# GpSimd's residual multiplications and additions held until later weight additions of the feed-forward are done

### Which function is being tuned?

```python
x = layer_norm(ALPHA * x + mixed, ln1_g[l], ln1_b[l])
ff = jnp.square(jax.nn.relu(x @ w_up[l])) @ w_down[l]
x = layer_norm(ALPHA * x + ff, ln2_g[l], ln2_b[l])
```

### Which lines change?

POOL gets two more waits in each layer. The multiplications wait until `t_ready` has reached 4 x 4 of the layer, that is for the four steps of `weight_sums(3)`, the weight additions of the fourth unit; the additions wait for 4 x 6, the end of `weight_sums(5)`, those of the sixth. Everything else stays as it is.

```diff
                 pool.wait_ge(sx_ready, 4 * (l + 1))
+                pool.wait_ge(t_ready, 4 * (FFN_UNITS * l + 4))
                 for t in range(TT):
                     pool.wait_ge(back_low_full, TT * l + t + 1)
                     pool.wait_ge(back_high_full, TT * l + t + 1)
                     pool.tensor_tensor(ytok[:, t, :, :], ytok[:, t, :, :], norm_rows[:, 0, :, :], ALU.mult).then_inc(xaff_ready, 1)
+                pool.wait_ge(t_ready, 4 * (FFN_UNITS * l + 6))
                 for t in range(TT):
                     pool.wait_ge(xaff_ready, 4 * l + t + 1)
                     pool.tensor_tensor(ytok[:, t, :, :], ytok[:, t, :, :], norm_rows[:, 1, :, :], ALU.add).then_inc(xaff_ready, 1)
```

### What did one profiled run look like?

One profiled execution on the slowest core, in us unless ns is written; L12 is line 12 of the kernel. 1 busy time (PEld: TensorE's weight loads), 2 busy tenths in 40 slices (PEclk: granted clock), 3 DMA queues, 4 the chain that ended last, 5 costly groups with the idle time before them and its releaser, 6 DMA issues.

```text
span 1305.7 us, 34027 instructions
## 1 busy us (share of the span) xinstructions
PE 1290.9 (99%) x15139; PEld 1145.4 (88%) x15139; DVE 941.4 (72%) x1602; ACT 424.2 (32%) x928; POOL 176.8 (14%) x164
## 2 busy tenths in 40 slices
PE   8999999999999999999999999999999999999998
PEld 7975899988898589998877889999999986999986
DVE  4985797656688479868781779897888845866753
ACT  2254333321225433432054424545742103100101
POOL 3100322020000032204125010003200100011100
PEclk9999999999999999999999999999999999999999
DMA  9632567577433256757639897335645554645550
GB/s 327 202 129 97 194 228 286 201 265 249 152 140 129 97 194 237 279 205 267 238 94 245 163 262 191 131 118 191 211 132 186 174 192 130 194 152 175 179 177 33
DMA packets 132930, 243.16 MB, mean 186 GB/s; under 512 B 7238, under 2 KB 37726, under 8 KB 132274
## 3 DMA queue, kind: packets, MB, share of 16 engines
q1 hardware_dynamic: 122506, 218.00, 49.0%
q0 software_dynamic: 9872, 22.80, 7.3%
q10 hardware_dynamic: 407, 0.20, 0.1%
HBM read 231.49 MB, written 6.34 MB: 182 GB/s over the span
## 4 chain that ended last, share of the span: by engine, by line
PE 85%; DVE 9%; DMA 3%; issue 1%; ACT 1%; POOL 1%; SPq 0%; DVEq 0%
PE acc L2191 53%; PE scr L2191 16%; PE pvw L2191 8%; DVE mid L1509 2%; DMA ring<-in_w_up 1%; PE scr L2801 1%; PE ptb L2305 1%; DMA ring<-in_w_mem_kv 1%; PE scr L2296 1%; PE ptb L2191 1%; DVE ring L1341 1%; PE pvw L2811 1%; PE pvw L2315 1%; DVE ring L1281 1%; DVE work L1343 1%
## 5 line engine op out<-in xcount | busy, mean ns | idle before, releaser
L2191 PE MATMUL acc<-y,ring 128*64 128x128 f32 (+1 forms) x2048 | 154.0, 283 | 0.0
L2191 PEld LDWEIGHTS acc<-y,ring 128*64 128x64 f32 (+1 forms) x2048 | 139.5, 142 | 7.5 <-issue 1.3
L2191 PE MATMUL acc<-ring,big 128*128 128x256 f32 (+1 forms) x376 | 115.6, 454 | 0.0
L2191 PEld LDWEIGHTS acc<-ring,big 128*128 128x128 f32 x376 | 70.6, 190 | 33.4 <-issue 27.0
L2191 PE MATMUL acc<-ring,hid 128*128 128x256 f32 (+1 forms) x364 | 99.1, 417 | 0.0
L2191 PE MATMUL acc<-x,ring 128*64 128x128 f32 (+1 forms) x1472 | 98.9, 278 | 0.0
L2191 PEld LDWEIGHTS acc<-x,ring 128*64 128x64 f32 (+1 forms) x1472 | 89.6, 139 | 4.7 <-issue 3.2
L899 ACT ACTIVATE ring<-ring,silc 128x512 f32<-128x512 f32 x96 | 60.1, 709 | 94.9 <-DMA ring<-in_ada_w 94.9
L2191 PEld LDWEIGHTS acc<-ring,hid 128*128 128x128 f32 x364 | 68.4, 190 | 22.2 <-issue 14.9
L2191 PE MATMUL acc<-ysq,ring 128*64 128x128 f32 x1184 | 71.3, 273 | 0.0
L1281 DVE TENSOR_TENSOR ring<-ring 128x2048 f32<-128x2048 f32 (+1 forms) x24 | 44.2, 1842 | 35.0 <-ACT ring L899 34.6
(11 more groups left out here) (579 smaller groups left out, 2749.2 us busy)
## 6 DMA issues: line engine op xcount, KB each, us to landing
ring<-in_w_in SPq DMA_DIRECT2D x24, 2048.0 KB, 10.7
ring<-in_w_up SPq DMA_DIRECT2D x16, 2048.0 KB, 8.9
ring<-in_w_down SPq DMA_DIRECT2D x16, 2048.0 KB, 8.0
ring<-in_ada_w SPq DMA_DIRECT2D x12, 2048.0 KB, 12.7
ring<-in_w_ffn_in SPq DMA_DIRECT2D x22, 1024.0 KB, 7.0
ring<-in_w_out SPq DMA_DIRECT2D x6, 2048.0 KB, 8.0
ring<-in_w_o_ssd SPq DMA_DIRECT2D x4, 2048.0 KB, 8.5
ring<-in_w_ffn_out SPq DMA_DIRECT2D x4, 2048.0 KB, 8.0
```

The source lines that it names most:

```text
L2191: ins = pe.matmul(dst, w, m, start=start, stop=stop, is_transpose=turned, skip_group_check=True)
```

### How fast was the old version?

| | |
|---|---|
| median of 3 runs | 1306.95 us (1306.64 to 1307.97) |
| the profiled execution | 1307.77 us, span 1305.7 us |
| granted clock of PE, mean | 0.999 |
| PE busy | 1290.9 us, 99% |
| DVE busy | 941.4 us, 72% |
| ACT busy | 424.2 us, 32% |
| POOL busy | 176.8 us, 14% |

### What did the forecast say?

TensorE was taken as the bound, carrying 85% of the chain that ended last. Terms: -1.8 + 5.0 + 2.8 + 0.4 = +6.4, and +1.45 for the clock: +7.9 us on 1306.95, giving 1314.9 us, range 1310.0 to 1318.0.

### Faster or slower?

Change in run time: +0.52%.

The changed kernel takes 1314.03 us (median of 4 runs, 1312.71 to 1315.51), the kernel before in the same runs 1306.80 us. The ratio is 1.0052, with a 95% interval of 1.0040 to 1.0064: slower by 7 us. The forecast was 1314.9, in a range from 1310.0 to 1318.0. The profiled execution is the shortest of the four, 1312.71 us with a span of 1310.7, 5.0 us above that of before. The new waits stand ahead of the shifted lines, so that L1345 is now the third weight addition (L1343 before), L1283 the first step of `ada_sums`, L901 is ScalarE's scaling, L568 and L572 are the multiplications and additions, and L581 to L586 the token sums.

A forecast was written before the change was run, and what follows sets the result against it.

The forecast's parts named there:

- The gain: Start of each layer's feed-forward: PE's waits for L1385 and L1343 go, 0.9 us per layer, 1.8 us in all.
- Multiplications and additions for nothing: At their new places behind weight_sums(3) and weight_sums(5): cost 0, or at most one short turn nobody waits for.
- The pause in layer 0, 5.0 us: Unit 6: queued token sums delay DVE 6.1 us against 1.05 us slack, so PE's m6 waits 5.0 us.
- The pause in layer 1, 2.8 us: Unit 6: the same 6.1 us delay of DVE against 3.3 us slack, so m6 waits 2.8 us.
- The 0.2 us at m4: Behind m6 in unit 6: DVE ends combine(5) slightly late for product m4, 0.2 us per layer.
- The clock: Behind layer 0's pause the clock falls, 1.65 us less 0.2 covered, +1.45; nothing in layer 1.
- (A): Rival: the clock stays at 1.00 through both pauses, 1313.4 us; chance 0.28.
- (B): Rival: the clock falls in both layers, another 1.45 us, 1316.4 us; chance 0.13.
- (C): Rival: DVE wins some turns against POOL, two fewer turns in each layer, 1309.0 us; chance 0.08.
- (D): Rival: the collision at ada_sums(2) is no stall and only the gain is left, 1305.1 us; chance 0.07.

The follow-up runs named there:

- no_affine: The kernel before, with the residual's four multiplications and additions cut to one column, so its result is incomplete: 1305.97 us against 1307.54, ratio 0.9990.
- add_wait: The changed kernel without the multiplications' new wait; only the additions wait, for weight_sums(5): 1314.66 us against 1307.88 for the kernel before, ratio 1.0053.
- fill: The changed kernel with one PE product done twice in unit 6 of each layer, ahead of m6: 1314.72 us, ratio 1.0048 to the kernel before.
- again: The changed kernel measured again, unedited: 1313.73 us against 1307.54 for the kernel before, ratio 1.0052.
- again3: The changed kernel unedited, a further execution with a profile: 1313.98 us, span 1311.9.
- late_sums: The changed kernel with the token sums of the first two eighths also waiting for the end of weight_sums(6): 1307.25 us against 1307.54, ratio 0.9996.
- spread_sums: The changed kernel with the first eighth's token sums held until weight_sums(6) is done, the second's until weight_sums(8): 1306.28 us against 1307.17, ratio 0.9994.
- mul_wait: The changed kernel without the additions' new wait; multiplications wait for weight_sums(3), additions follow at once: 1320.57 us against 1307.88 for the kernel before, ratio 1.0095.

### Why the prediction came out as it did

The time was forecast 0.9 us too high, and the direction, the place and the mechanism of the pauses are those that were written down. One term, the pause in layer 0, was twice too large, and the reason given for the clock did not hold. Step by step:

- **The gain**, 1.8 us: 1.9 in the trace. Measured from the start of the transposes to m2 of unit 6, each layer is 0.95 us shorter. `no_affine` has 1.6 in the medians. But the removal of the multiplications was not needed for it, as `add_wait` shows; I had not asked which half does it.
- **Multiplications and additions for nothing**: right. L1382 waited its turn (it took 1.19 and 1.06 us instead of 0.42), and nobody waited for it. They began at 178.40 and 203.80 against 178.8 and 204.4.
- **The pause in layer 0, 5.0 us: this step failed in its size.** It was 2.4 to 2.7 us in the five profiles in which all eight token sums were behind the additions and PE had no filler, the first one among them (2.58). Two terms were off. The larger is the start of `ada_sums(2)`: I moved the one landing that the trace of before shows, 15.8 us after the issue (207.29, issued at 191.53), by 0.9 us to get 211.5, but in these runs it took about 14 and DVE began at 209.4 to 209.7 (210.8 in the one that was 1.1 us late from the start). Of the kernels with the whole pile only `fill` had a late landing, and its pause would have been 4.4 us. The other is the turns: 5.3 us for 6.1, since a turn was nearly over when DVE arrived.
- **The pause in layer 1, 2.8 us**: 2.36 to 2.87 in these profiles.
- **The 0.2 us at m4**: about 0.05 where the clock stayed.
- **The clock.** I charged one fall, in layer 0 and at 1.65 us. The first profile has this, at 1.7. But the reason that I gave (5.0 us is long enough, 2.8 is not) does not hold: of eleven pauses in which PE was idle for 2.4 to 2.9 us, six had a fall behind them and five had none, and one of the six was in layer 1. With both pauses near 2.6 us the forecast's +1.45 is right only as an average: the five profiles of that pile without a filler have five falls, none in `again`, which is the case of (A), two in `again3`, which is that of (B). The Trainium skill, "TensorE: Matmul & The Clock Gate", section "HAM oscillation — how this bites in real kernels", has it that an idle gap that is long enough puts the array back to half clock. The runs agree that a gap between matmuls can do it (0.50 from 224 to 226 us); for what is long enough the measurement decides, and there a pause of 2.41 us had a fall behind it and one of 2.87 us had none.

That the number came so near is in part luck. With the sizes of the first profile the same sum is -1.9 + 2.6 + 2.5 + 1.7 = +4.9, as between the two profiled spans (5.0), and against the profiled execution the forecast, 1315.7, was 3.0 us too high. Between the medians it is only 0.9, because the profiled execution of before lay 0.8 us above the median that the forecast started from, and that of the changed kernel 1.3 below its own. What the longer executions had more of is only hinted at: those of 1314.56 and 1315.51 us have mean granted clocks of 0.996 and 0.997, the two shorter ones 0.998.

Of the rivals, (C) has no run for it: in no timeline of `ada_sums(2)` and `weight_sums(6)` did DVE get two turns in a row while POOL had work waiting. (D) is what `late_sums` and `spread_sums` make of the kernel, by taking the pile away. In the profiles the spread of the changed kernel's times is the chance of the falls and of the landing. That it explains the longest execution, 1317.06 us, is argued and not shown, as it has no profile; its mean granted clock of 0.995, below the 0.996 of `again3` with two falls, speaks for it. Open is why the median of `late_sums` shows only 0.3 us of the gain, and what decides whether the clock falls.

No version that computes the whole result beats the kernel before by more than its interval. The most that this place has to give is the 0.1% of `no_affine`.

### What carries over to other kernels?

When an engine's work is moved, follow its queue and not the moved instructions: here these found their idle places, and the eight that stood behind them were pushed into the one unit where VectorE had 1 to 3 us to spare. In these runs GpSimd and VectorE pay for each meeting with a full instruction of the other, so the price of a collision is a count of turns, less the slack of whoever waits for VectorE. A slack that rests on a transfer's landing is as uncertain as the landing (13.8 to 15.8 us for the same 2 MB in layer 0), and should be a range from the start.

### What did the runs show of the hardware?

**Turns.** Wherever both had operations on SBUF queued, GpSimd and VectorE alternated in these profiles, one instruction each: a 128x1024 subtraction of 1.22 us took 2.29 beside 128x512 sums and 3.37 beside 128x1024 ones, and a VectorE operation with an input in PSUM kept its 0.68 us. The Trainium skill, "SBUF — State Buffer", section "Who interferes with whom", calls it an exclusive lock on the shared port pair, held for the whole instruction, and counts in a VectorE instruction with two SBUF inputs; the trace agrees (2.29 us is one instruction of each, about 1.15 + 1.1).

**The clock's fall is not decided by the length of the pause alone.** Idle stretches of 2.68 us (`again`, layer 0) and of 2.58 us (first profile, layer 0) lie side by side, the one without a fall, the other with one. A fall cost 1.5 to 1.7 us behind pauses of 2.4 to 2.7, and 2.1 and 2.9 us behind those of 4.7 to 4.9:

```profile
198.00:200.00 2.00, 0.05 (x2) 0.05 (x2) 1.97 (x2) 0.00 (x0) 0.82 (x1) 0.77 1.05 393
200.00:202.00 2.00, 2.00 (x20) 2.00 (x22) 2.00 (x3) 0.00 (x0) 0.00 (x0) 0.50 1.04 386
202.00:204.00 2.00, 2.00 (x22) 2.00 (x20) 1.93 (x5) 0.00 (x0) 0.00 (x0) 0.50 0.47 173
204.00:206.00 2.00, 2.00 (x24) 2.00 (x22) 2.00 (x3) 1.74 (x3) 0.00 (x0) 0.52 0.01 2
```

These are the stretches behind the pause of `mul_wait` in layer 0: the clock is down before PE starts again, and stays at 1.2 GHz for some 6 us of work.
